# The opening of a two-stream diffusion step: the shift vector by columns on VectorE, TensorE with the scale and the first sums of squares

### What is the reference?

```python
def _adaln(cvec, w, b):
    m = jax.nn.silu(cvec) @ w + b
    return m.reshape(cvec.shape[0], 1, N_MOD, D_MODEL)

def _modulate(x, mod, s, g):
    h = _rms_norm(x, g)
    return h * (1 + mod[:, :, 3 * s + 1]) + mod[:, :, 3 * s]

def _ffn_sublayer(x, mod, s, g, w13, w2):
    return x + 0.5 * mod[:, :, 3 * s + 2] * _swiglu(_modulate(x, mod, s, g), w13, w2)
```

### What does the change do?

The scale stays on TensorE. The shift is made by VectorE by columns, in the manner of `ada_blocks`: `shift_block(k)`, eight times three multiply-and-reduce instructions, and `shift_out`. For that the shift's blocks are stored transposed, and `crow` is loaded by SyncE ahead of x (L606) and gets its silu on ScalarE first thing. ScalarE issues the scale's four pairs, GpSimd the shift's four. The squares are no longer added by VectorE: each of the eight squared blocks stays in `sq0`, and TensorE sums it over partitions (`first_sums(k)`, eight matmuls for each block), two blocks of squares behind each of the scale's blocks 4 to 7. TensorE's wait for all constants comes behind the scale's block 3. On VectorE the order is: shift blocks 0 to 5, the variances, weight block 0, shift block 6, `half_diag(0, 0)`, weight block 1, shift block 7, the two outputs, the norm's scale, and the lines. SyncE issues the first two weight blocks at once and waits for the last shift pair ahead of the third.

```diff
 sp.dma_start(cc, a["cc"]).then_inc(cc_ld, 16)
+sp.dma_start(crow.rearrange("p s c -> p (s c)"), a["crow"].to_broadcast([P, 2 * BW])).then_inc(first_crow, 16)
 for k in range(0, KD, 2):
     sp.dma_start(x_cols[:, k:k + 2, :], ...).then_inc(x_ld[k // 2], 16)
...
-sp.wait_ge(ada1_load[4], 16)
 for i, (kind, n) in enumerate(ORDER):
+    if i == 2:
+        sp.wait_ge(ada1_load[ADA1 // 2 - 1], 16)
...
-for b in range(2):
+for b in range(KD // 2, KD):
     pool.dma_start(ada1[b], a["ada"][2 * b:2 * b + 2]...).then_inc(ada1_load[b], 16)
 norm_pow(0)
-pool.wait_ge(ada_mm, 2)
-row_load(crow)
...
-for b in range(4, ADA1, 2):
+for b in range(0, KD, 2):
     act.dma_start(ada1[b // 2], a["ada"][b:b + 2]...).then_inc(ada1_load[b // 2], 16)
...
+act.wait_ge(first_crow, 16)
+act.activation(crow, crow, ACT.Silu).then_inc(crow_done, 1)
+for k in range(KD):
+    act.wait_ge(x_ld[k // 2], 16)
+    act.activation(sq0[:, k, :], x_cols[:, k, :], ACT.Square).then_inc(x_sq, 1)
+split(0, 0)
+split(1, 1)
+act.wait_ge(ada_op, 2 * KD)
+act.activation(acc[0:2, :], bank2(0)[0:2, :], ACT.Copy).then_inc(ada_rowc, 1)
 act.wait_ge(ada_ev, 2)
...
+def shift_block(k):
+    dve.wait_ge(ada1_load[(KD + k) // 2], 16)
+    for i, (c0, c1, row, to) in enumerate(((0, BW // 2, 0, 0), (BW // 2, BW, 0, 2), (0, BW, 1, 1))):
+        dve.wait_ge(shift_op, 3 * k + i)
+        at = ada1[(KD + k) // 2][:, k % 2, c0:c1]
+        dve.tensor_tensor_reduce(at if row else unused[0], at, crow[:, row, c0:c1], 1.0, 0.0,
+                                 ALU.mult, ALU.add, acol[:, k, to:to + 1]).then_inc(shift_op, 1)
...
+dve.wait_ge(crow_done, 1)
+for k in range(KD - 2):
+    shift_block(k)
 dve.wait_ge(const_ld, 144)
 for h in range(2):
     half_var(0, h)
-first_out(0)
-norm_scale(0, 0)
-half_diag(0, 0)
-split(0)
-split(1)
+split(0)
+shift_block(KD - 2)
+half_diag(0, 0)
+split(1)
+shift_block(KD - 1)
+shift_out()
+scale_out()
+norm_scale(0, 0)
-half_lines(0, 0, 0, 0, {1: shift_out})
+half_lines(0, 0, 0, 0, {1: lambda: half_diag(0, 1)})
...
+def first_sums(k):
+    pe.wait_ge(x_sq, k + 1)
+    for h in range(2):
+        for i in range(NS):
+            at = h * HT + i * ST
+            mm = pe.matmul(ps[0:ST, 6 + h, i:i + 1], sq0[:, k, at:at + ST], ones[:, 0:1],
+                           start=(k == 0 and i == 0), stop=True, skip_group_check=True)
+        if k == KD - 1:
+            mm.then_inc(st_mm, 1)
+for k in range(KD):
+    pe.wait_ge(ada1_load[k // 2], 16)
+    src = ada1[k // 2][:, k % 2, :]
+    for c in range(2):
+        mm = pe.matmul(ps[0:2, c, :], sc[:, k, :], src[:, c * 512:(c + 1) * 512],
+                       start=(k == 0), stop=(k == KD - 1))
+    mm.then_inc(ada_op, 2)
+    if k == 3:
+        pe.wait_ge(const_ld, 144)
+    if k >= 4:
+        first_sums(2 * k - 8)
+        first_sums(2 * k - 7)
+pe.wait_ge(ada_rowc, 1)
+for m in range(KD):
+    mm = pe.matmul(ps[:, SCALE_BANK, 2 * m:2 * m + 2], acc[0:2, m * P:(m + 1) * P],
+                   ident[0:2, 0:2], start=True, stop=True)
+mm.then_inc(ada_mm, 1)
+half_rb(0, 0)
 half_rb(0, 1)
-row_to_columns(1)
 ffn(0, 0)
```

More of the change, by code:

```diff
@@ L48 @@
 ADA_VECS = 2 * NMOD
-FIRST_BANK = [5, 0]
+SCALE_BANK = 2
 ADA_UP = [[2, 1, 2, 0, 0, 2, 0, 1, 0, 1, 0, 2, 0, 1, 0, 1, 0, 1, 0, 1, 0, 0],
@@ L108 @@
 NS = HT // ST
-SQ_DONE = [sum(MH[n] + 2 * (KD - MH[n]) for n in range(nn)) for nn in range(8)]
-SQ_ADDS = [sum(MH[n] - 1 + 2 * (KD - MH[n]) for n in range(nn)) for nn in range(8)]
+SQ_DONE = [sum(MH[n] + 2 * (KD - MH[n]) for n in range(1, nn)) for nn in range(8)]
+SQ_ADDS = [sum(MH[n] - 1 + 2 * (KD - MH[n]) for n in range(1, nn)) for nn in range(8)]
 X_H0 = [0] + [sum(KD - MH[n] for n in range(1, nn)) for nn in range(1, 8)]
@@ L336, in build @@
         crow = place("crow", 2 * BW, at=crow_at).rearrange("p (s c) -> p s c", s=2)
-        acc = place("acc", 2 * BW, at=crow_at).rearrange("p (s c) -> p s c", s=2)
+        acc = place("acc", BW, at=e_at)
+        sq0 = place("sq0", KD * T, at=g_at).rearrange("p (k t) -> p k t", k=KD)
         el = [e_h]
@@ L437, in build @@
         silu_done = sem("silu_done")
+        x_sq, shift_op, first_crow = sem("x_sq"), sem("shift_op"), sem("first_crow")
         up_free = sem("up_free")
@@ L524, in worked @@
         def worked(b):
-            return 4 * KD + 3 * b + 3
+            return 2 * KD + 3 * b + 3
         def product(q, f, m):
@@ L853, in norm_sq @@
             def norm_sq(k, nn, ready, h=None):
-                if not nn:
-                    act.wait_ge(x_ld[k // 2], 16)
-                elif h == 0:
+                if h == 0:
                     act.wait_ge(x_h0, X_H0[nn] + k - MH[nn] + 1)
@@ L862, in norm_sq @@
                     act.wait_ge(sq_add, summed(nn, k - 2, h or 0))
-                elif nn:
+                else:
                     act.wait_ge(st_mm, 2 * nn)
@@ L951, in first_pairs @@
                 act.activation(g2[:, u, 0, :], tmp_g[:, u % 2, :], ACT.Copy).then_inc(g_hi, 1)
-                if f == 0 and q < 2:
-                    row_silu(crow, 2 * q + 1)
+                if f == 0 and q == 1:
+                    row_silu(crow, 2)
                 if seven:
@@ L1028, in ffn @@
                 if q == 0:
-                    row_silu(crow_em, 2)
+                    row_silu(crow_em, 1)
                 for j in range(4):
@@ L1372, in ada_out, with shift_out, scale_out @@
                 dve.tensor_tensor(dst[:, :, 0:1], dst[:, :, 0:1], acol[:, :, 2:3], ALU.add).then_inc(ada_ev, 1)
[L1374 to L1379, removed]
+            def shift_block(k):
[5 more added lines that the diff above has]
+                                             ALU.mult, ALU.add, acol[:, k, to:to + 1]).then_inc(shift_op, 1)
+            def shift_out():
+                dve.wait_ge(shift_op, 3 * KD)
+                dst, b = mod[:, 0, :, :], adab[:, 0, :].rearrange("p (m o) -> p m o", o=1)
+                link(dve.tensor_tensor(dst, acol[:, :, 0:2], b.to_broadcast([P, KD, 2]), ALU.add))
+                dve.tensor_tensor(dst[:, :, 0:1], dst[:, :, 0:1], acol[:, :, 2:3], ALU.add).then_inc(ada_ev, 1)
+            def scale_out():
+                dve.wait_ge(ada_mm, 1)
+                dve.tensor_tensor(mod[:, 1, :, :], ps[:, SCALE_BANK, 0:16].rearrange("p (m s) -> p m s", s=2),
+                                  adab[:, 1, :].rearrange("p (m o) -> p m o", o=1).to_broadcast([P, KD, 2]), ALU.add
                                   ).then_inc(ada_ev, 1)
@@ L1400, in norm_scale @@
             def norm_scale(l, s):
-                dve.wait_ge(ada_ev, NMOD * l + 3 * s + 2 if l or s else 1)
+                dve.wait_ge(ada_ev, NMOD * l + 3 * s + 2)
                 link(dve.tensor_scalar(amul, mod[:, NMOD * l + 3 * s + 1], 1.0, None, ALU.add))
```

5 lines of the change are left out of this document (1 added, 4 removed).

### Where does the old version spend its time?

One profiled execution on the slowest core, in us unless ns is written; L12 is line 12 of the kernel. 1 busy time (PEld: TensorE's weight loads), 2 busy tenths in 40 slices (PEclk: granted clock), 3 DMA queues, 4 the chain that ended last, 5 costly groups with the idle time before them and its releaser, 6 DMA issues.

```text
span 3016.9 us, 46631 instructions
## 1 busy us (share of the span) xinstructions
PE 2926.4 (97%) x18078; PEld 2695.2 (89%) x18078; DVE 2099.7 (70%) x4086; ACT 1175.8 (39%) x2139; POOL 322.0 (11%) x439
## 2 busy tenths in 40 slices
PE   7999999999999999999999999999999998999998
PEld 3999999988778999998999998688686976999998
DVE  3888987746658988878779774554536546856756
ACT  4333434344556343346344343222222223634433
POOL 1000003110002000012000011210303005100001
PEclk9999999999999999999999999999999999999999
DMA  6344343511002433322323322323122331123221
GB/s 231 122 131 140 102 141 110 174 58 41 29 29 72 148 98 125 125 98 74 116 85 125 98 91 83 112 83 127 56 86 96 92 125 42 54 80 93 72 88 63
DMA packets 87884, 295.64 MB, mean 98 GB/s; under 512 B 10544, under 2 KB 14928, under 8 KB 86768
## 3 DMA queue, kind: packets, MB, share of 16 engines
q1 hardware_dynamic: 66256, 219.36, 22.4%
q0 software_dynamic: 15232, 56.76, 6.1%
q10 hardware_dynamic: 6176, 16.54, 1.5%
HBM read 285.14 MB, written 7.49 MB: 97 GB/s over the span
## 4 chain that ended last, share of the span: by engine, by line
PE 89%; DVE 5%; ACT 3%; issue 2%; POOL 1%; DMA 1%; POOLq 0%; DVEq 0%; ACTq 0%
PE ps L2228 30%; PE ps L2261 20%; PE ps L2394 12%; PE ps L2129 11%; PE ps L2144 3%; PE ps L2665 2%; PE ps L2674 2%; PE ps L2190 2%; PE ps L2451 1%; PE ps L2419 1%; PE ps L2653 1%; PE ps L2201 1%; PE ps L2434 1%; PE ps L2342 1%; DMA ada<-in_ada 1%
## 5 line engine op out<-in xcount | busy, mean ns | idle before, releaser
L2261 PE MATMUL ps<-g,w 128*128 128x320 f32 x4224 | 625.9, 309 | 1.3 <-DVE x L1472 1.3
L2261 PEld LDWEIGHTS ps<-g,w 128*128 128x128 f32 x4224 | 621.5, 188 | 2.3 <-issue 1.5
L2228 PE MATMUL ps<-h,w 128*128 128x320 f32 x3744 | 583.5, 311 | 15.2 <-ACT swu L925 11.8
L2228 PEld LDWEIGHTS ps<-h,w 128*128 128x128 f32 x3744 | 559.3, 189 | 18.6 <-ACT swu L925 12.9
L2228 PE MATMUL ps<-e,w 128*128 128x320 f32 x2808 | 438.6, 310 | 0.0
L2228 PEld LDWEIGHTS ps<-e,w 128*128 128x128 f32 x2808 | 419.9, 188 | 0.0
L1345 DVE TENSOR_TENSOR w<-raw,w 128x1024 fp32r<-128x1024 f32 (+1 forms) x243 | 276.6, 1141 | 187.1 <-ACT w L825 170.0
L2394 PE MATMUL ps<-w,h 128*128 128x512 f32 x1620 | 376.8, 392 | 7.3 <-DVE rk L2015 4.2
L2394 PEld LDWEIGHTS ps<-w,h 128*128 128x128 f32 x1620 | 304.1, 189 | 73.0 <-issue 4.7
L838 ACT ACTIVATE w<-w2s 128x512 fp32r<-128x512 f32 x312 | 193.1, 630 | 267.9 <-DVE w2s L1495 79.9
L825 ACT ACTIVATE w<-raw 128x1024 fp32r<-128x1024 f32 x123 | 128.6, 1062 | 234.0 <-PE ps L2129 124.9
(11 more groups left out here) (256 smaller groups left out, 3629.5 us busy)
## 6 DMA issues: line engine op xcount, KB each, us to landing
raw<-in_ws SPq DMA_DIRECT2D x303, 512.0 KB, 3.6
cond<-in_ada POOLq DMA_DIRECT2D x80, 512.0 KB, 3.8
raw<-in_ws SPq DMA_DIRECT2D x96, 384.0 KB, 3.1
raw<-in_ada SPq DMA_DIRECT2D x32, 512.0 KB, 3.5
cond_em<-in_ada POOLq DMA_DIRECT2D x16, 512.0 KB, 3.8
ada<-in_ada ACTq DMA_DIRECT2D x6, 1024.0 KB, 21.7
rst<-in_state ACTq DMA_DIRECT2D x4, 1024.0 KB, 4.8
out_new_state<-rsx ACTq DMA_DIRECT2D x8, 512.0 KB, 2.6
```

What stands on the lines that cost most here:

```text
L2228: mm = pe.matmul(ps[:, 4 * s + bank, 0:HT], w2[:, at // 2, wi, c:c + P], rhs(k, ri), start=start and k + wi + ri == 0, stop=(k == 3 and wi ...
L2261: mm = pe.matmul(pair_half(pr, half), w2[:, slot_of(n), wi, c:c + P], half_of(g2[:, k, ri, :], half), start=k + wi + ri == 0, stop=(k == n ...
```

### How long did it take before?

| what | value |
|---|---|
| median of 3 runs | 3019.69 us (3018.28 to 3019.98) |
| span of the profiled execution | 3016.9 us |
| its time beside the span | not listed apart from the three runs; their median is 2.8 us above the span |
| mean granted TensorE clock | 0.992 of full speed |
| TensorE matmul busy | 2926.4 us, 97% of the span |
| VectorE, ScalarE, GpSimd busy | 70%, 39%, 11% |
| first matmul of the feed-forward (L2190) | at 54.25 us |

### Faster or slower?

The edit cost 0.62% of the run time.

| kernel | median, us | runs | ratio to before, 95% interval |
|---|---|---|---|
| before | 3018.99 | 4 | |
| changed | 3036.97 (3033.66 to 3041.26) | 4 | 1.0062 [1.0049, 1.0075] |

The change costs 18 us, 0.62%. The forecast was 3032.4, slower by 0.42%, and the range went to 3042. The profiled execution took 3035.61 us, with a span of 3033.8. Its page shows that TensorE is as busy as before and that only the clock of the first slice has dropped: there the row PEclk begins with 7, where before it had 9.

What follows compares the result with a forecast made beforehand. TensorE's stream was taken as the bound: constants 35.4 + loop 16.9 + clock 2.0 + tail 12.7 put the mark at 67.0 us, 12.7 later; span 3016.9 + 12.7 + 2.8 gave 3032.4 us, range 3022 to 3042.

Steps and rivals of the forecast that it cites:

- three of the signs: Expected in the changed profile: sums end at 52 to 57 us, mark at 65 to 69, four rounds of about 4.2.
- One sign of being wrong: The forecast counted itself wrong if the time between mark and end changed by more than 2 us.
- The shift of the mark decides: Mark, the feed-forward's first matmul (54.25 us before): its shift of 12.7 to 12.8 us reaches the end nearly whole.
- The constants land last and gate block 4, at 35.4 us: Opening: TensorE waits behind the scale's block 3 for the last constant, landing at 35.4 us (bounds 28.8 and 40).
- The landing of the third pair: Scale's third pair lands at 28.8 us instead of 24.2; this was the lower bound for the loop's start.
- The loop's work, 16.9 us at full clock: TensorE's four rounds, each one scale block and two first_sums: 4.21 us each, 16.9 us together.
- The clock, 2.0 us: TensorE idles ahead of the loop and restarts at 1.2 GHz: 2.0 us lost, bounds 0 and 16.9.
- Rival (b): TensorE's loop stays at 1.2 GHz throughout: 14.9 us on top, 3047.3 us; chance 0.11.
- The tail, 12.7 us: From the end of the sums to the mark, VectorE's remaining steps take 12.7 us (bounds 12.3 and 13.5).
- Rival (a): Loads, not constants, set the loop: constants in by 28.8 us, time 3023.8 us, slower by 0.14%; chance 0.08.
- Rival (c): Sums' weight loads hide under dense passes, 6.9 us of the loop remain, time 3022.4 us; chance 0.03.
- Rival (d): GpSimd's queue is served late, constants and third pair in by 24.7 us: 3017.0 us, 0.09% faster; chance 0.04.

Runs made afterwards that it cites:

- E2: Changed kernel with the five constants the opening reads issued ahead of crow and x, the other four waited for later: 3029.37 us, ratio 1.0034.
- E5: Changed kernel with ten unused dense matmuls on TensorE between the scale's block 3 and the wait for the constants: 3033.46 us, ratio 1.0050.
- E4: Changed kernel with the squares added up by GpSimd and one first sum behind the scale's block 7: 3022.22 us, ratio 1.0012.
- E1: The changed kernel again without an edit: 3038.15 us, ratio 1.0063.
- E3: Changed kernel with all eight shift blocks, the shift's output and both weight low parts ahead of the variances on VectorE: 3033.00 us, ratio 1.0047.
- E10: The kernel of E5 once more, for a second profiled execution: 3037.48 us, one run.
- E7: Changed kernel with E3's order, E4's additions and the opening's five constants issued by ScalarE ahead of its pairs: 3016.01 us, ratio 0.9993.
- E9: Changed kernel with opening constants packed in one DMA ahead of crow, sums in TensorE's pair waits, E3's order slightly varied: 3017.19 us, ratio 0.9994.
- E6: Changed kernel with all eight first sums behind the scale's block 7, the same work: 3034.38 us, ratio 1.0055.

### Why was the prediction right, and the one term that was wrong?

The direction and the size came out of the mechanism that was forecast: late constants, sums on TensorE's path, VectorE's order behind them. One term was far too small, and three of the signs that were named for the profile did not come: the sums ended at 61.6 us (named: 52 to 57), the mark came at 73.4 (65 to 69), and the four rounds took 5.5 to 7.3 us (about 4.2). One sign of being wrong did come: the distance from mark to end changed by 2.3 us, and more than 2 had been named.

- *The shift of the mark decides.* Right in the main: the mark moved by 19.2 us and the span by 16.9; in E2 to E5 the distance from mark to end stayed within 1 us of the first profile's. Over all profiled executions it lies between 2960.0 and 2963.2 us.
- *The constants land last and gate block 4, at 35.4 us.* Right, at 35.94, and E2 shows that it was this wait. The landing of the third pair was right too, 28.8 forecast and 29.1 measured. Two slips cancelled in part: the queues had moved 13.26 MB by 35.94 us, not 12.8, and at the third pair the bytes named add up to 9.97 MB, not 10.1. That `mhalf` would be issued only at 16.84 us, 6.2 us later than before, was not in the forecast.
- *The loop's work, 16.9 us at full clock.* Right: the execution of E5 that ran warm took 16.8. E4 shows that most of the loop was the sums.
- *The clock, 2.0 us.* This is the term that was mis-sized. It cost 8.7 us in the first profile (25.6 less 16.9) and 11.5 in E1. I had taken the price from the start of the kernel, where dense work follows the idle time and the clock rises once. Here 2.4 us of tiny matmuls follow each dense block, and the clock rose and fell again, twice in the loop. Both ends that I had named, 0 and 16.9, hold it; what was seen runs from 0 (E5, filled) to 11.5 (E1). The rows of the small matmuls behind 49 us were the nearer ones, and I named them but did not price the term by them. With 8.7 in the place of 2.0 the sum is 3039.1, less 0.8 for the tail. Rival (b), the loop at low clock throughout, lay in the direction of the miss: of its 14.9 us on top, 6.7 came in the first profile.
- *The tail, 12.7 us.* 11.9 measured. Most of the difference is the two shift blocks, which stood at 2.60 and 2.73 us instead of 2.85 each, and the small steps. E3 shows that VectorE's order made 4.1 us of it, and that the last two shift blocks and low parts were free to go elsewhere.
- *Rival (a)*, loads without the constants, fell with the landing of the last constant, 6.8 us behind the third pair. *Rival (c)*, hiding sums, fell: at full clock 32 records still take 2.4 us. *Rival (d)* fell: GpSimd's first pair landed at 14.7, as before.

That the range, 3022 to 3042, held the result is in part luck. Its upper end was drawn for constants 4.6 us later than forecast and for twice the clock's cost. The constants were on time, and the clock cost over four times its term; the room left for the constants covered it. The point forecast was 4.6 us short although the mark came 6.4 us behind its 67.0. In the profiled execution 2.3 us of the difference are the shorter distance from mark to end, and 1.0 is a slip of the sum: it put the median 2.8 us above the span, but those were two executions, and within each one the time is about 1.8 us above the span (3035.61 and 3033.8).

A page of the Trainium skill bears on the missed term: TensorE: Matmul & The Clock Gate, section What's actually happening, says of the slow matmuls at a kernel's start that their number varies from run to run of the same kernel. In the loop the trace shows the like, with 16.8 and 24.5 us for the same instructions in E5 and E10.

### What carries over to other kernels?

A wait for a whole group of small loads is a wait for the last of them, and beside full queues each took a turn of about 3 us here whether it had 8 or 72 KB (E7): pack what the opening reads into one array and put it first (2.7 us in E9). Sums over partitions moved from an adding engine to TensorE, one block at a time, multiply tiny matmuls: here 128 records, 9.9 us at full clock and 13.0 to 15.9 as they ran behind or between dense blocks in E6 and E1; add in an engine's idle time first, and sum once or a few times. And look at what stands behind a new wait in an engine's order: here two blocks whose data had long landed stood there, and moving them and the low parts gave back 4.1 us for nothing.

### What did the runs show of the hardware that was not expected?

- One kernel, one core: TensorE's clock in a loop of dense and tiny matmuls was granted at 1.00 in one execution, 0.66 in another, on another chip (E5, E10); on one chip alone the times spread over 9.3 us (3028.09 to 3037.38 in E5). Before, 15 to 21 runs spread over 4 us. A single profile would have settled the wrong account.
- VectorE's multiply-and-reduce of 512 columns took 1.8 to 1.9 us instead of 0.69 while GpSimd added two tensors of SBUF (E4, E7), and that of 1024 columns 2.4 instead of 1.2. The page SBUF — State Buffer of the Trainium skill, section SBUF: two separate sides, says that the two engines share a pair of ports that whichever starts first holds for its whole instruction, VectorE when both of its inputs lie in SBUF and GpSimd's instruction reads SBUF. The trace fits: each long one is 1.1 to 1.2 us longer, less than one addition of GpSimd (1.52 us alone, about 2 beside VectorE), and one that started ahead of the addition kept its 0.69.
- A DMA of 28 KB behind four other small ones took 13.4 us to land (E7), one of 236 KB near the head of its queue, behind 8 KB alone, 2.7 us (E9).
